# A hybrid decoder step on eight cores: the chunk inverse kept as two blocks of 64 columns, state products per head, and a reordered last phase

## Chip, cores and metric

The kernel runs on all 8 cores of one Trainium2 chip; the same program runs on every core with its own inputs, and no core talks to another. The metric is the device time of the slowest core, in microseconds (us). TensorE is called PE here, its weight loads PEld, VectorE DVE, ScalarE ACT, GpSimd POOL and the queue that issues the DMAs SP.

## The reference, cut to what matters

One layer of a decoder on a prompt of 2048 tokens and 8 samples of 8 tokens, width 1024. After an RMS norm and one projection, twelve heads of width 64 run a delta rule with a data-dependent decay, beside them a small pooling mixer; both are gated, merged and projected, and a SwiGLU of width 2816 follows.

```python
def step(s, inp):                                  # per token and head
    r_t, w_t, k_t, v_t, kk_t, a_t = inp
    sa = jnp.einsum('bhvk,bhk->bhv', s, -kk_t)
    s = (s * w_t[:, :, None, :] + sa[..., None] * (kk_t * a_t)[:, :, None, :]
         + v_t[..., None] * k_t[:, :, None, :])
    return s, jnp.einsum('bhvk,bhk->bhv', s, r_t)
...
x = x + _rmsnorm(merged @ w_out, g_mix_post)
h = _rmsnorm(x, g_ffn_pre)
gt, up = jnp.split(h @ w_ffn_in, 2, axis=-1)
x = x + _rmsnorm((jax.nn.silu(gt) * up) @ w_ffn_out, g_ffn_post)
```

## The kernel before

Each core owns 256 tokens of the prompt and one sample, but carries the recurrence through all tokens in front of its own (padded to 2048), so all cores do the same work. There are three phases, one after the other, each with its own buffers and semaphores. Every engine runs its program in the written order; the order is made by hand, and the engines meet only at semaphores.

**Phase a** (to 428 us) computes the projection in three products per weight slab (high by high, high by low, low by high part) and writes it to DRAM.

**Phase b** (432 to 1373 us) goes through the tokens in chunks of 128, one chunk per turn of `body(t, u, n)`. Turns 0 to 13 need only the state ("early"), turns 14 and 15 are the core's own tokens ("full"), turn 16 is the sample with n = 8, and turn 17 only finishes. In turn t the chunk t gets its matrices and its inverse, while the chunk q = t - 1 is solved and its state is taken on. For every head the recurrence inside a chunk needs the inverse of a unit triangular 128x128 matrix `ph + pl`. On PE a turn goes: `inner` (L1316, L1317) and transposes of v, keys and betas (L1095); the matrices of the chunk, `be` and `ke` times `ar` (L1150 in early turns, L1144 and L1145 in full ones), contracted over 64 rows, even heads on the upper and odd heads on the lower half of the array; `solve` (L1328) among them; the transposes L1174 of the first guess; `states` (L1349, L1350) for q, two heads per 128x128 product of which only the two diagonal quarters are read. Then come the levels. DVE meanwhile masks the matrices by predicated copies (L925, L926), forms `ph` (L932) and for the third group the first guess (L936); POOL forms it for the first two (L685) and the low part `pl` (L721).

**The levels** double the size of the inverted diagonal blocks: from 2 to 4, up to 64, in levels 0 to 4, and level 5 joins the two blocks of 64. The twelve heads go in three groups g of four. A level of a group is: `first_product` (PE, L1282, `ph` times the inverse `t16`, into `pB`), a mask on DVE (L955, 128x512 into `x16`), `second_products` (PE, L1294 gives the new inverse, L1300 its transpose, into a pair of banks of `pA` or `pC`), and copies back to SBUF: ACT copies the inverse of every group (L785) and the transpose of groups 0 and 2 (L789), DVE the transpose of group 1 (L959). `first_product` of group 2 stands at the head of the next level, ahead of `second_products` of group 0, and waits there for the copy of the level before. Level 5 works on 64x64 quarters only (L1280, L952); dummy products `keep_clock` (L1090) stand among them. Inside the levels stand the head of the next chunk (`head_sums`, L1240 and L1244, after level 3's group 1) and `take_state` (L1026) after level 0 on DVE. A residual step in higher precision (L1307 to L1309, L974), the last product L1224 and L983 close the turn.

**Phase c** (1377 us to the end) computes outputs of 264 tokens transposed: 8 slabs of branch products, 8 of `w_out`, 44 of the SwiGLU's first matrix and 16 of its second. For each slab SP loads 512 KB (four raw buffers), ACT rounds it to the high part (L1481) and DVE forms the low part (L1525), both into three split buffers (`NSPLIT`). Between `w_out` and the SwiGLU stand two norms in a row: sums by PE (L1621), a power by POOL, a diagonal by DVE and its spread by PE (L1625), then per block of 128 channels DVE scales (L1553) and adds the residual (L1557), ACT squares, DVE adds up; a second sum, power and spread; and DVE scales again (L1588), ACT and DVE split (L1506, L1590). Only then the first SwiGLU product starts.

## Time and profile before

| | us |
|---|---|
| median of 3 runs (lowest to highest) | 1692.78 (1687.45 to 1693.79) |
| the profiled execution, its own time | 1690.14 |
| its span, slowest core (core 2) | 1688.3 |
| spans of the eight cores | 1662.8 to 1688.3 |
| PE busy in the span | 1449.0 (86%) |
| DVE busy | 1015.8 (60%) |
| ACT busy | 667.7 (40%) |
| POOL busy | 387.7 (23%) |

A matmul record holds the time from its start to the end of its result, so dense products overlap in it, and "x4" with one duration is a run of four records. Products of 32-bit data have two records each. "Idle before <-X" names what ended the wait of that engine. The granted clock is a share of 2.4 GHz and has two levels, 0.5 and 1.

### The profile page before, as it was taken

To read this page: it belongs to the slowest core of one execution; us is meant where nothing else is said; L and a number is where in the kernel's file an instruction comes from. 1 tells how busy PE (TensorE), PEld (TensorE's weight loads), DVE (VectorE), ACT (ScalarE), POOL (GpSimd) and SP (SyncE) were. 2 spreads that over 40 slices of the span, in tenths; PEclk is the share of its full clock that TensorE was granted. 3 is DMA by queue.
4 is the path that set the end of the run, shared out by engine and by line. 5 is a ranking of instruction groups with operands and counts; after the bars stand their busy time and mean duration, and the time that the engine had idled before them with its cause. 6 is when DMAs were issued, how large, how long until landed. Compare 5 with 4: busy or idle time off the path is not lost. (4 is left out here: it accounts for less than half of the span.)

```text
span 1688.3 us, 31516 instructions; the slowest of 8 cores (1662.8 to 1688.3 us)
## 1 busy us (share of the span) xinstructions
PE 1449.0 (86%) x12857; PEld 1326.8 (79%) x12857; DVE 1015.8 (60%) x2006; ACT 667.7 (40%) x1266; POOL 387.7 (23%) x298
## 2 busy tenths in 40 slices
PE   6989999999488889888898888988778738599996
PEld 6989999999477777777777777776667428599996
DVE  5745555793367766777777776776552126655544
ACT  4111101232255555666655555564251103344441
POOL 2000000473123332323333332332422210000000
PEclk8989999999689999999999999999985559799998
DMA  5522122274400000000000000110000136245551
GB/s 171 179 70 73 55 69 72 81 194 116 114 14 21 22 22 22 22 22 2 22 22 22 22 22 22 32 35 3 6 26 2 31 107 230 87 141 184 191 193 55
DMA packets 87917, 117.88 MB, mean 70 GB/s; under 512 B 15392, under 2 KB 71200, under 8 KB 87648
## 3 DMA queue, kind: packets, MB, share of 16 engines
q1 hardware_dynamic: 87776, 115.88, 22.7%
q8 instruction: 104, 1.70, 0.4%
q14 instruction: 37, 0.30, 0.1%
HBM read 95.09 MB, written 20.77 MB: 69 GB/s over the span
## 5 line engine op out<-in xcount | busy, mean ns | idle before, releaser
L63 PE MATMUL a_pp<-a_xh,a_wh 128*128 128x384 f32 (+2 forms) x824 | 265.4, 322 | 13.6 <-DVE a_wl L182 10.6
L64 PE MATMUL a_pp<-a_xl,a_wh 128*128 128x384 f32 (+2 forms) x824 | 263.7, 320 | 0.0
L65 PE MATMUL a_pp<-a_xh,a_wl 128*128 128x384 f32 (+2 forms) x824 | 263.7, 320 | 0.0
L955 DVE TENSOR_TENSOR b_x<-b_pB,b_lvl 128x512 f16<-128x512 f32 (+1 forms) x246 | 157.7, 674 | 72.8 <-PE b_pB L1282 71.3
L63 PEld LDWEIGHTS a_pp<-a_xh,a_wh 128*128 128x128 f32 x824 | 160.6, 195 | 14.6 <-issue 11.3
L64 PEld LDWEIGHTS a_pp<-a_xl,a_wh 128*128 128x128 f32 x824 | 160.6, 195 | 0.0
L65 PEld LDWEIGHTS a_pp<-a_xh,a_wl 128*128 128x128 f32 x824 | 160.2, 194 | 0.0
L1525 DVE TENSOR_TENSOR c_wl<-c_wraw,c_wh 128x1024 fp32r<-128x1024 f32 (+1 forms) x76 | 99.5, 1310 | 87.8 <-ACT c_wh L1481 87.8
L1282 PE MATMUL b_pB<-b_t,b_ph 128*128 128x128 f16 (+1 forms) x984 | 92.2, 218 | 46.9 <-DVE b_x L955 25.3
L1282 PEld LDWEIGHTS b_pB<-b_t,b_ph 128*128 128x128 f16 (+1 forms) x984 | 59.2, 96 | 75.7 <-DVE b_x L955 38.9
L785 ACT ACTIVATE b_t<-b_pA 128x512 f16<-128x512 f32 (+1 forms) x147 | 80.9, 550 | 68.7 <-PE b_pA L1294 65.4
L785 ACT ACTIVATE b_t<-b_pC 128x512 f16<-128x512 f32 (+1 forms) x147 | 85.3, 580 | 57.1 <-PE b_pC L1294 57.1
L1481 ACT ACTIVATE c_wh<-c_wraw 128x1024 fp32r<-128x1024 f32 (+1 forms) x76 | 85.1, 1119 | 33.6 <-DMA c_wraw<-in_w_branch 19.7
L364 DVE SCALAR_TENSOR_TENSOR a_out<-a_dif,a_mu,a_raw 128x384 f32<-128x384 f32 (+2 forms) x85 | 76.1, 895 | 28.0 <-DMA s_fm<-a_out 19.8
L182 POOL TENSOR_TENSOR a_wl<-a_wraw,a_wh 128x1024 fp32r<-128x1024 f32 x29 | 72.4, 2514 | 50.0 <-ACT a_wh L178 50.0
L716 POOL TENSOR_TENSOR b_rn<-b_rn,b_mhalf 128x12 f32<-128x12 f32 (+1 forms) x17 | 38.5, 2267 | 192.1 <-DVE b_rn L994 192.1
L685 POOL TENSOR_TENSOR b_tt<-b_ph,b_w 128x512 f16<-128x512 f16 (+1 forms) x34 | 37.6, 1108 | 146.2 <-DVE b_ph L932 146.2
L1473 POOL TENSOR_TENSOR c_rstd<-c_rstd,c_mhalf 128x3 f32<-128x3 f32 x3 | 2.6, 852 | 294.8 <-DVE c_rstd L1542 294.8
L852 ACT ACTIVATE b_xu<-b_pD 128x768 f32<-128x768 f32 (+1 forms) x34 | 27.5, 810 | 103.6 <-PE b_pD L1328 72.7
L249 POOL TENSOR_TENSOR a_rstd<-a_rstd,a_mhalf 128x3 f32<-128x3 f32 x6 | 5.9, 991 | 271.0 <-DVE a_rstd L321 271.0
L178 ACT ACTIVATE a_wh<-a_wraw 128x1024 fp32r<-128x1024 f32 x38 | 39.4, 1055 | 72.3 <-DMA a_wraw<-in_w_in 63.6
L974 DVE TENSOR_TENSOR b_x<-b_pB,b_ident 128x512 f16<-128x512 f32 (+1 forms) x51 | 33.3, 661 | 57.2 <-PE b_pB L1309 57.1
(274 smaller groups left out, 4138.2 us busy)
## 6 DMA issues: line engine op xcount, KB each, us to landing
c_wraw<-in_w_ffn_in SPq DMA_DIRECT2D x44, 512.0 KB, 3.5
a_wraw<-in_w_in SPq DMA_DIRECT2D x38, 512.0 KB, 4.6
b_fm<-s_fm SPq DMA_DIRECT2D x14, 832.0 KB, 5.7
c_wraw<-in_w_ffn_out SPq DMA_DIRECT2D x16, 704.0 KB, 4.6
s_fm<-a_out SPq DMA_DIRECT2D x52, 192.0 KB, 1.9
a_xraw<-in_xT SPq DMA_DIRECT2D x16, 384.0 KB, 5.8
s_fm<-a_out SPq DMA_DIRECT2D x33, 128.0 KB, 1.7
c_wraw<-in_w_branch SPq DMA_DIRECT2D x8, 512.0 KB, 10.6
```

The source lines that it names most:

```text
L63: pe.matmul(out, lhs[0], rhs[0], start=first, stop=False)
L64: pe.matmul(out, lhs[0], rhs[1], start=False, stop=False)
L65: return pe.matmul(out, lhs[1], rhs[0], start=False, stop=last)
L178: act.activation(slot(i)[0], wraw[:, i % NWRAW], ACT.Copy).then_inc(wh_done, 1)
L182: eng.tensor_tensor(slot(i)[1], wraw[:, i % NWRAW], slot(i)[0].bitcast(F32), ALU.subtract).then_inc(sem, 1)
L364: dve.scalar_tensor_tensor(out[:, b, 0:w], dif[:, 0:w], mu[:, s:s + 1], raw[:, b, 1:1 + w], ALU.mult, ALU.add).then_inc(mixed_done, 1)
L716: pool.tensor_tensor(rn[0:n, 1], rn[0:n, 0], mhalf[0:n], ALU.pow).then_inc(S["rn"], 1)
L785: act.activation(dst, src, ACT.Copy).then_inc(S["tc"], 1)
L955: dve.tensor_tensor(x16[0:n, hs, 0:n], bank(pB, g % 2, n), lb, ALU.mult).then_inc(S["xm"], 1)
L1282: mm = pe.matmul(o[0:n, 0:n], ph[0:n, k, 0:n], t16[0:n, k, 0:n], start=True, stop=True)
L1481: act.activation(wh[:, i % NSPLIT, 0:width(i)], wraw[:, i % NRAW, 0:width(i)], ACT.Copy).then_inc(wh_done, 1)
L1525: dve.tensor_tensor(wl[:, i % NSPLIT, 0:width(i)], wraw[:, i % NRAW, 0:width(i)], wh[:, i % NSPLIT, 0:width(i)].bitcast(F32), ALU.subtract ...
```

## The change

Three things change.

**The inverse.** In levels 0 to 4 the two 64x64 diagonal blocks of a head are kept on 64 columns, the upper block on partitions 0 to 63 and the lower on 64 to 127, in `inv64`, with the inverse and its transpose side by side. First and second products become two products of 64x64 each instead of one of 128x128, and all second products of a group signal once, after the last. The mask on DVE is 128x256. One copy by ACT takes inverse and transpose together (128x512); DVE copies nothing in these levels. After level 4 two copies per group (64 partitions x 512) place the blocks in the full layout `inv`, which is cleared once at the start. The first guess is formed by two instructions of 64x256 per group, on POOL with a wait after each. Level 5 is unchanged but for its operands. The second products wait for the copy four groups back.

**Matrices and states.** The products L1150, L1144 and L1145 are issued for two heads in turn, so that neighbours use different halves of the array's rows. The two heads' semaphores come together, and a pair from the fifth head on waits for the masks of both heads four back. `states` computes one 64x64 product per head and operand in place of one 128x128 for two heads.

**Phase c.** Five split buffers in place of three; ACT and DVE split the next slab ahead of the merge's own rounding. The residual adds move to POOL. The SwiGLU's input is no longer scaled by the norm's row: ACT and DVE split `x` times the gain at once (into the memory of `o`), and the row multiplies the products afterwards (two more DVE operations for each of the 22 blocks). The second norm's sums (now over two blocks, 12 records in place of 6) and its spread stand behind the second and third SwiGLU slab on PE. One Silu is run ahead of the phase.

```diff
-        lvl, w1 = m.sb("lvl", [P, 5, P]), m.sb("w1", [P, P])
+        lvl, w1 = m.sb("lvl", [P, 5, HB]), m.sb("w1", [P, HB])
...
-        t16, tt16, x16 = (m.sb(x, [P, H, P], F16) for x in ("t16", "tt16", "x16"))
+        inv = m.sb("inv", [P, 3, 2, 4, P], F16)
+        inv64 = m.sb("inv64", [P, 3, 2, 4, HB], F16)
+        x16, x64 = m.sb("x16", [P, H, P], F16), m.sb("x64", [P, H, HB], F16)
...
+        def first64(g, n):
+            return pB[0:n, g % 2, 0:256].rearrange("p (h t) -> p h t", h=4)[:, :, 0:min(n, HB)]
...
+            i = 3 * l + g
+            return (pC, pA)[i % 2][0:n, i // 2 % 2].rearrange("p (w h t) -> p w h t", w=2, h=4)[:, :, :, 0:min(n, HB)]
...
-                pool.tensor_tensor(tt16[0:n, hs, 0:n], ph[0:n, hs, 0:n], w1[0:n, None, 0:n].broadcast_to([n, 4, n]), ALU.mult).then_inc(S["t2t"], 1)
+                w = min(n, HB)
+                for i, r in enumerate(blocks(n)):
+                    pool.tensor_tensor(inv64[r, g, 1, :, 0:w], ph[r, hs, r], w1[r, None, 0:w].broadcast_to([w, 4, w]), ALU.mult).then_inc(S["t2t"], 1)
+                    pool.wait_ge(S["t2t"], done(4 * t + len(blocks(n)) * g + i))
...
+                        act.activation(inv64[0:n, g, 0, :, 0:min(n, HB)], bank64(g, n), ACT.Copy).then_inc(S["t2s"], 1)
...
+                            if joins(l):
+                                src, dst = joined(g)
+                                act.activation(dst, src, ACT.Copy).then_inc(S["tc"], 1)
+                                if g in ACT_TTC:
+                                    act.wait_ge(S["tpt"], done(3 * t + g))
+                                    src, dst = joined_transpose(g)
+                                    act.activation(dst, src, ACT.Copy).then_inc(S["ttc"], 1)
+                            elif last64(l, n):
+                                for r in blocks(n):
+                                    ins = act.activation(inv[r, g, :, :, r], second64(l, g, P)[r, :, :, 0:min(n, HB)], ACT.Copy)
+                                ins.then_inc(S["tc"], 1)
+                            else:
+                                act.activation(inv64[0:n, g, :, :, 0:min(n, HB)], second64(l, g, n), ACT.Copy).then_inc(S["tc"], 1)
...
+            dve.memset(inv[:], 0.0).then_inc(S["zeroed"], 1)
...
+                                lb = lvl[0:n, l, None, 0:w].broadcast_to([n, 4, w])
+                                dve.tensor_tensor(x64[0:n, hs, 0:w], first64(g, n), lb, ALU.mult).then_inc(S["xm"], 1)
...
+                    for h0 in range(0, steps(t), 2):
...
+                        pair_of_heads = [(h, (pA, pA, pB, pB)[h % 4][0:n, h % 2]) for h in (h0, h0 + 1)]
...
+                            for w, keys in enumerate((be, ke)):
+                                for h, p in pair_of_heads:
+                                    o = p.rearrange("p (w a t) -> p w a t", w=2, a=2)
+                                    mm = pe.matmul(o[:, w, :, 0:n], keys[q_(h), h // 2, 0:n], ar[q_(h), u, h // 2, :, 0:n], start=True, stop=True)
+                                    if w == 1:
+                                        mm.then_inc(S["ah"], 1)
...
+                                    b = h0 // 2 * 2 + i
+                                    for h, p in pair_of_heads:
+                                        mm = pe.matmul(p[:, (2 * w + i) * P:(2 * w + i + 1) * P], keys[q_(h), b], ar[q_(h), u, b, 0], start=True, stop=True)
+                                        if w == i == 1:
+                                            mm.then_inc(S["ah"], 1)
...
+                        for r in blocks(n):
+                            mm = pe.matmul(first64(g, P)[r, h, 0:w], ph[r, k, r], inv64[r, g, 0, h, 0:w], start=True, stop=True)
...
+                if 3 * l + g >= 4:
+                    pe.wait_ge(S["tc"], done(lix(t, l, g) - 4))
+                o, w = second64(l, g, P), min(n, HB)
+                for h in range(4):
+                    for r in blocks(n):
+                        pe.matmul(o[r, 0, h, 0:w], inv64[r, g, 1, h, 0:w], x64[r, 4 * g + h, 0:w], start=True, stop=True)
+                        mm = pe.matmul(o[r, 1, h, 0:w], x64[r, 4 * g + h, 0:w], inv64[r, g, 1, h, 0:w], start=True, stop=True)
+                mm.then_inc(S["tp"], 1)
...
+            def join(t, g):
+                pe.wait_ge(S["tc"], done(lix(t, 5, g) - 2))
+                if g == 2:
+                    join_wait(pe, t, 0)
                 for h in range(4):
                     k = 4 * g + h
-                    mm = pe.matmul(bank(p, 0, P)[rows, h, cols], tt16[rows, k, rows], x16[rows, k, cols], start=True, stop=True)
+                    mm = pe.matmul(bank(pair(g), 0, P)[low, h, top], tt16(k)[low, low], x16[low, k, top], start=True, stop=True)
                 mm.then_inc(S["tp"], 1)
-                if before[0] >= 0:
-                    ttc_wait(pe, t, *before)
                 for h in range(4):
                     k = 4 * g + h
-                    mm = pe.matmul(bank(p, 1, P)[cols, h, rows], x16[rows, k, cols], tt16[rows, k, rows], start=True, stop=True)
+                    mm = pe.matmul(bank(pair(g), 1, P)[top, h, low], x16[low, k, top], tt16(k)[low, low], start=True, stop=True)
...
-                    o, cols = blk(pD, b), slice(b * P, b * P + P)
-                    pe.matmul(o, bet[0:n, u2, cols], xu[0:n, 1, cols], start=True, stop=False)
-                    mm = pe.matmul(o, ket[0:n, u2, cols], vt[0:n, u2, cols], start=False, stop=True)
+                    o, cols = blk(pD, b), (hc(2 * b), hc(2 * b + 1))
+                    for r, c in zip((top, low), cols):
+                        pe.matmul(o[r, r], bet[0:n, u2, c], xu[0:n, 1, c], start=True, stop=False)
+                    for r, c in zip((top, low), cols):
+                        mm = pe.matmul(o[r, r], ket[0:n, u2, c], vt[0:n, u2, c], start=False, stop=True)
...
-NRAW, NSPLIT = 4, 3
+NRAW, NSPLIT = 4, 5
...
+        hT = o
+        sq8 = gate
...
+            def add_residual(r):
+                for c in range(KB):
+                    pool.wait_ge(yn_done, done(KB * r + c))
+                    pool.tensor_tensor(x[:, c], x[:, c], y[:, c], ALU.add).then_inc(x1_done, 1)
+            power(0)
+            pool.wait_ge(x_in, landed(0))
+            add_residual(0)
+            power(1)
+            power(2)
+            add_residual(1)
...
+            act.activation(warm[:], ones[:], ACT.Silu)
...
+                act.activation(hT[:, c, 0], x[:, c], ACT.Copy, scale=gffn[:, c:c + 1]).then_inc(hh_done, 1)
+                act.activation(sq8[:, c], x[:, c], ACT.Square).then_inc(xsq_done, 1)
...
+                hi_w(FFN0 + 2 * f + NSPLIT)
+                act.wait_ge(z_done, done(f))
                 act.wait_ge(gu_done, done(f - 2))
-                act.wait_ge(slab_done, done(FFN0 + 2 * f))
-                act.activation(sg[:, f % 2], pa[:, f % 2, 0:TO], ACT.Silu).then_inc(silu_done, 1)
-                hi_w(FFN0 + 2 * f + NSPLIT)
+                act.activation(sg[:, f % 2], zf[:, f % 2], ACT.Silu).then_inc(silu_done, 1)
...
+                if r == 1:
+                    dve.tensor_copy(row1[:], prow[:, 0:TO]).then_inc(row_kept, 1)
...
+            def scaled_y(c, gain):
+                dve.scalar_tensor_tensor(y[:, c], y[:, c], gain[:, c:c + 1], prow[:, 0:TO], ALU.mult, ALU.mult).then_inc(yn_done, 1)
+            def lo_h(c):
+                dve.wait_ge(hh_done, done(c))
+                dve.scalar_tensor_tensor(hT[:, c, 1], x[:, c], gffn[:, c:c + 1], hT[:, c, 0].bitcast(F32), ALU.mult, ALU.subtract).then_inc(hl_done, 1)
+            def fold():
+                dve.wait_ge(xsq_done, done(KB - 1))
+                for i, w in enumerate((4, 2)):
+                    dve.tensor_tensor(sq8[:, 0:w], sq8[:, 0:w], sq8[:, w:2 * w], ALU.add).then_inc(fold_done, 1)
+                    dve.wait_ge(fold_done, done(i))
             for i in range(NSPLIT):
                 lo_w(i)
...
+                scaled_y(c, gpost)
+                if c > 1:
+                    lo_h(c - 2)
+            lo_h(KB - 2)
+            lo_h(KB - 1)
+            fold()
             mean_row(1)
-            for c in range(KB):
-
-                dve.wait_ge(hh_done, done(c - 2))
-                dve.scalar_tensor_tensor(mf[:, c % 2], x[:, c], gffn[:, c:c + 1], prow[:, 0:TO], ALU.mult, ALU.mult).then_inc(hf_done, 1)
-                dve.wait_ge(hh_done, done(c))
...
+                dve.tensor_tensor(zf[:, f % 2], pa[:, f % 2, 0:TO], row1[:], ALU.mult).then_inc(z_done, 1)
...
+                dve.tensor_tensor(mf[:, f % 2], pb[:, f % 2, 0:TO], row1[:], ALU.mult).then_inc(zu_done, 1)
...
+                dve.tensor_tensor(mf[:, f % 2], sg[:, f % 2], mf[:, f % 2], ALU.mult).then_inc(gu_done, 1)
+                lo_w(FFN0 + 2 * f + 1 + NSPLIT)
...
+                    if (f, half) == (0, 1):
+                        sums(1)
+                    if (f, half) == (1, 0):
+                        spread(1)
```

## Rows read from the trace of the kernel before

**Rows 1.** Windows, core 2: span, then busy PE, PEld, DVE, ACT, POOL; clock; DMA; GB/s.

```profile
...
513.50:564.00 50.50, 45.15 (x492) 39.70 (x492) 34.09 (x66) 27.60 (x57) 15.66 (x11) 0.96 0.08 18
...
705.90:753.10 47.20, 41.91 (x483) 36.42 (x482) 34.07 (x66) 27.43 (x58) 15.66 (x11) 1.00 0.07 20
...
1448.50:1480.70 32.20, 13.39 (x49) 10.40 (x50) 19.01 (x54) 8.38 (x19) 1.71 (x2) 0.57 0.11 33
...
```

**Rows 2.** The same view of core 0, one turn.

```profile
...
563.90:612.80 48.90, 43.55 (x493) 38.12 (x493) 34.06 (x65) 27.54 (x58) 15.76 (x11) 0.99 0.07 19
...
```

**Rows 3.** Timeline of VectorE, one early turn: start us, us, what, idle before.

```profile
...
710.18 0.44 DVE L925 COPY_PREDICATED b_lT<-b_mask,b_pA 128x256 f32<-128x256 uint32 x1 [3.35 <-issue]
...
715.84 0.06 DVE L917 MEMSET b_pace<- 128x1 f32 x1 [1.28 <-PE b_pA L1150]
...
717.33 1.25 DVE L932 TENSOR_TENSOR b_ph<-b_lT,b_ident 128x512 f16<-128x512 f32 x1
...
720.03 1.89 DVE L955 TENSOR_TENSOR b_x<-b_pB,b_lvl 128x512 f16<-128x512 f32 x3 [0.72 <-PE b_pB L1282]
...
722.71 1.10 DVE L1026 TENSOR_TENSOR b_st<-b_sc,b_pD 64x384 f32<-64x384 f32 x2
...
757.45 0.44 DVE L925 COPY_PREDICATED b_lT<-b_mask,b_pA 128x256 f32<-128x256 uint32 x1 [3.43 <-issue]
...
```

**Rows 4.** Timeline of TensorE, same turn.

```profile
...
708.98 0.71 PE L1150 MATMUL b_pA<-b_ar,b_be 64*128 64x128 f32 x4
...
711.73 2.89 PE L1328 MATMUL b_pD<-b_xu,b_tt 128*128 128x64 f32 x24
...
716.65 0.44 PE L1349 MATMUL b_pD<-b_xu,b_bet 128*128 128x128 f32 x2
...
719.38 0.39 PE L1174 MATMUL b_pC<-b_ident,b_tt 128*128 128x128 f16 x4
...
720.78 0.40 PE L1282 MATMUL b_pB<-b_t,b_ph 128*128 128x128 f16 x4 [0.56 <-DVE b_x L955]
...
724.60 0.40 PE L1282 MATMUL b_pB<-b_t,b_ph 128*128 128x128 f16 x4 [1.06 <-DVE b_x L955]
...
726.98 0.87 PE L1282 MATMUL b_pB<-b_t,b_ph 128*128 128x128 f16 x8
...
727.69 0.39 PE L1294 MATMUL b_pC<-b_x,b_tt 128*128 128x128 f16 x4
...
728.85 0.38 PE L1282 MATMUL b_pB<-b_t,b_ph 128*128 128x128 f16 x4
...
729.83 0.87 PE L1282 MATMUL b_pB<-b_t,b_ph 128*128 128x128 f16 x8
...
```

**Rows 5.** Timeline of ScalarE, third level of the same turn.

```profile
...
728.11 0.60 ACT L785 ACTIVATE b_t<-b_pC 128x512 f16<-128x512 f32 x1 [0.30 <-PE b_pC L1294]
...
729.56 0.62 ACT L785 ACTIVATE b_t<-b_pC 128x512 f16<-128x512 f32 x1
...
```

**Rows 6.** Timeline of TensorE, the join of that turn.

```profile
...
738.96 0.28 PE L1280 MATMUL b_pB<-b_t,b_ph 64*64 64x64 f16 x4 [0.21 <-DVE b_x L952]
...
739.08 0.19 PE L1294 MATMUL b_pA<-b_x,b_tt 64*64 64x64 f16 x1
...
739.18 0.22 PE L1300 MATMUL b_pA<-b_tt,b_x 64*64 64x64 f16 x2
...
```

**Rows 7.** Timelines of POOL and TensorE, and a DMA row of the page.

```profile
...
723.90 0.84 POOL L691 TENSOR_TENSOR b_st<-b_st,b_ep 128x384 f32<-128x384 f32 x1 [3.57 <-DVE b_st L1026]
...
1453.29 1.74 PE L1625 MATMUL c_prow<-c_diag,c_ones_row 128*128 128x128 f32 x6 [2.85 <-DVE c_diag L1546]
...
1470.67 0.56 PE L63 MATMUL c_pa<-c_hT,c_wh 128*128 128x264 f32 x1 [1.59 <-DVE c_hT L1590]
...
1480.67 0.42 PE L63 MATMUL c_pb<-c_hT,c_wh 128*128 128x264 f32 x1
...
c_wraw<-in_w_branch SPq DMA_DIRECT2D x8, 512.0 KB, 10.6
...
```

More of the change, by code:

```diff
@@ L1201, in body @@
                                 head_rates(t + 1)
-                    for g in range(3):
-                        ttc_wait(pe, t, levels(n)[-1], g)
+                    for g in range(3 if n == P else 0):
+                        join_wait(pe, t, g)
                     pe.wait_ge(S["tc"], done(lix(t, levels(n)[-1], 2)))
@@ L1279, in first_product @@
                     if joins(l):
-                        mm = pe.matmul(o[low, top], ph[top, k, low], t16[top, k, top], start=True, stop=True)
+                        mm = pe.matmul(o[low, top], ph[top, k, low], t16(k)[top, top], start=True, stop=True)
                     else:
-                        mm = pe.matmul(o[0:n, 0:n], ph[0:n, k, 0:n], t16[0:n, k, 0:n], start=True, stop=True)
+                        w = min(n, HB)
+                        for r in blocks(n):
+                            mm = pe.matmul(first64(g, P)[r, h, 0:w], ph[r, k, r], inv64[r, g, 0, h, 0:w], start=True, stop=True)
@@ new lines, in second_products @@
+                for h in range(4):
+                    for r in blocks(n):
+                        pe.matmul(o[r, 0, h, 0:w], inv64[r, g, 1, h, 0:w], x64[r, 4 * g + h, 0:w], start=True, stop=True)
[5 more added lines that the diff above has]
+                    join_wait(pe, t, 0)
@@ L1397, in phase_c @@
         acc = m.sb("acc", [P, TO])
+        row1 = m.sb("row1", [P, TO])
         sg = m.sb("sg", [P, 2, TO])
@@ L1616, in product, with sums, spread @@
                 return mm
-            def row(r):
-                pe.wait_ge(acc_done, done(KB * (r + 1) - 1))
-                for a, (t, w) in enumerate(tiles):
-                    mm = pe.matmul(pst[0:w, a:a + 1], acc[:, t:t + w], ones[:], start=True, stop=True)
+            def sums(r):
+                if r == 1:
+                    pe.wait_ge(fold_done, done(1))
+                    for a, (t, w) in enumerate(tiles):
+                        for k in range(2):
+                            mm = pe.matmul(pst[0:w, a:a + 1], sq8[:, k, t:t + w], ones[:], start=k == 0, stop=k == 1)
+                else:
+                    pe.wait_ge(acc_done, done(KB * (r // 2 + 1) - 1))
+                    for a, (t, w) in enumerate(tiles):
+                        mm = pe.matmul(pst[0:w, a:a + 1], acc[:, t:t + w], ones[:], start=True, stop=True)
                 mm.then_inc(ss_done, 1)
+            def spread(r):
                 pe.wait_ge(diag_done, done(r))
@@ L1639, in _ @@
                 product(py[:, c % 2, 0:TO], i, mT, range(KB), True, True, ml_done if c == 0 else None).then_inc(slab_done, 1)
-            row(0)
-            row(1)
+            sums(0)
+            spread(0)
             for f in range(FB):
@@ L1651, in _ @@
                     pe.wait_ge(wl_done, done(i))
-                    pe.wait_ge(sq_done, done(2 * KB + c - 2))
+                    pe.wait_ge(sq_done, done(KB + c - 2))
                     product(py[:, c % 2, 0:TO], i, gT, range(half * KH, half * KH + KH), half == 0, half == 1,
                             gl_done if c == 0 else None).then_inc(slab_done, 1)
-            row(2)
+            sums(2)
+            spread(2)
     return m.sems, m.held
```

153 lines of the change are left out of this document (65 added, 88 removed).

## Prediction

> **What bounds the kernel now.** I first read the windows of core 2, the slowest. A steady early turn of phase b takes 47.2 us, and no engine is busy all through it: PE 41.9, DVE 34.1, ACT 27.4 [rows 1]. The same mask starts at 710.18 and at 757.45, so a turn is 47.27 us, and 13 such turns (1 to 13) are 615 us of the span [rows 3]. Then the timelines of one turn. Its first part is PE's: products, `solve`, matrices and `states` run without a gap, and the first products of the levels stand behind them [rows 4]. From there to the join it is a ring of waits, in which each engine is free for a while and none can start earlier. Take group 2 in the third level: the run of 8 at 726.98 ends with its four first products, ACT copies group 0 at 728.11 and group 2 at 729.56, and the next run of 8 is at 729.83, 2.85 us later [rows 4, 5]. The reader is to see that the ring passes through PE four times and ACT twice, and not through DVE's copy. In phase c, between the last `w_out` product and the end of the first SwiGLU slab, 32.2 us pass with PE busy for 13.4 and the clock at 0.57 [rows 1].
>
> **The levels.** The ring from one first product of group 2 to the next now is: 4 products at 0.056 (0.22, plus 0.02), second products to their end 0.39, gap 0.03, copy of group 0 0.60, gap 0.14, first products of group 0 0.28, second products 0.38, gap 0.05, copy of group 2 0.62, gap 0.12; sum 2.85 [rows 4, 5]. The change turns 4 products of 128 columns into 8 of 64, and in the second products 4 before the first signal into 16 before the only one. What counts is the spacing of 64-wide products on different parts of the array. The join shows both cases: four in the same part take 0.28 us with a first one of 0.19, so 0.029 apart; eight in two parts start between 739.08 and about 739.21, so 0.017 apart, with starts of L1300 between those of L1294 [rows 6]. The new upper and lower blocks are in different parts, so I take 0.017 and keep 0.029 as the bound. Then 8 first products take 0.14 and 16 second products 0.26 + 0.17 = 0.43, and the ring is 0.14 + 0.43 + 0.03 + 0.60 + 0.14 + 0.16 + 0.43 + 0.05 + 0.61 + 0.12 = 2.71. DVE's mask at half width and ACT's dropped copies are off this ring and give nothing in it: two of ACT's five copies per level go, two fifths of its work there, for 0.14 us.
>
> Where DVE was late more goes. From the first to the second level the ring takes 3.82 (720.78 to 724.60), because DVE does three masks, its copy and then `take_state`, from 722.71 on, 1.10, ahead of the next mask [rows 3, 4]. At half width a mask should take about the 0.44 of a 128x256 predicated copy, and the copy is gone, so the ring of 2.71 binds there: 1.1 saved. Second to fourth level: 2 x 0.14 = 0.3. The fourth ring holds `head_sums`, which stays: 0.1. The fifth level loses: two copies per group where group 1 and the ring had one; ACT's copies are 0.48 apart (three from 728.11 to 729.56), and six in place of the five now, with the last one's group two copies long, put the join 0.6 later [rows 5]. Sum 1.1 + 0.3 + 0.1 - 0.6 = 0.9 per turn.
>
> **The front of the turn.** Matrices: records of one half of the rows run about 0.137 apart, four heads take 2.75 us (708.98 to 711.73) as 20 such steps for 32 records, because the halves overlap only at the seams; alternating makes it 16 steps, 2.2 us, and the last two heads 8 steps in place of 12 [rows 4]. That is 1.1 us of PE. DVE waits 1.28 us at 715.84 for those two heads; it gets them 0.6 earlier, and is then the one that is late: masks, `ph` (1.25 beside POOL's work, where three masks of its width take 1.89, 0.63 each), first guess [rows 3]. `states` takes 2.73 us (716.65 to 719.38) [rows 4]: 24 products of half the columns in two column halves, 1.4 if they overlap as in the join and 2.7 if not; I take 1.4, which puts PE ahead of DVE, so the first levels start 0.6 earlier by DVE. POOL's first guess as two instructions with a wait may take 0.2 to 0.4 more per group; it delays PE to about 716.3, where `states` covers it; without the overlap of `states` the gain at the front would be 0.4. The first guess's transposes, ACT's copy and DVE's mask at half width bring the first group-2 product another 0.3 forward. Sum 0.9.
>
> So 1.8 us per early turn, 13 times 23.4. Turn 0 has no `solve` and no `states`: 1.0. Turn 14 has `states` alone on the path: 1.8 + 1.4 = 3.2. Turn 15 waits for the norm of turn 14's output and gains less: 1.5. Turn 16, with n = 8: 0.3. Clearing `inv` is DVE work while the first DMAs are awaited: 0. Phase b: 29.4 us.
>
> **Phase c.** The spread of the first norm ends at 1453.29 + 1.74 = 1455.0, and now the first SwiGLU product starts at 1470.67 and its slab ends at 1480.67 [rows 7]. After the change the first block needs, from 1455.0, DVE 0.48, an add by POOL (0.84 for 384 columns, so some 0.65 for 264), ACT 0.4, DVE 0.4 and gaps: a product at 1457.4. DVE then has two operations per block, some 0.9, ACT two, POOL one; 7 more blocks reach 1463.7 and the slab ends at 1464.4: 16.3 saved. If DVE slows beside POOL as `ph` does (1.25 for 0.63 [rows 3]), its second operation costs 0.35 more per block, 2.8 in all. The moved sums (12 records, 1.5) and spread (0.9) now stop PE between slabs, and the third block pair waits once for the row's products, 0.5. Net 13.4. The final adds overlap DVE's scaling: 0.8. The start of the phase loses: with five split buffers but four raw ones, ACT and DVE split slab 4 before the first merge, its load can only be issued when slab 0 is split, and a branch slab takes 10.6 us from issue to landing. I put the first merge some 6 later than now, when it stands right behind slab 0 [rows 7]. DVE's work per slab (a split of some 1.2 and four operations of 0.4) is then some 3.0 us, less than the stretch of a slab now, so it catches up; I take 1.6 as what is left of the delay at the last merge, between 0 and 6. Phase c: 13.4 + 0.8 - 1.6 = 12.6. In the SwiGLU DVE's 44 more operations of 0.4 find room, as DVE is busy for 60% of the span: 0.
>
> **Sum.** 29.4 + 12.6 = 42.0. The profiled execution took 1690.1 (span 1688.3), so 1648.1; the median of the runs is 2.7 above it, which gives 1651 us.
>
> **Rivals.** *The clock falls in the levels.* With the products overlapped, PE is busy for a smaller share of each ring, and stretches at 1.2 GHz cost: the turn from 513.5 to 564.0 took 50.5 us at a mean clock of 0.96 against 47.2 at 1.00, and one of core 0 took 48.9 at 0.99 [rows 1, 2]. For it: the turns' ends already fall now and then. Against: the same levels are followed by `head_sums` and dummy products. At 1.7 once a turn the gain of a turn is all but gone: 1651 + 15 x 1.7 = 1676. At 3.3: 1651 + 49 = 1700. It decides from one fall per turn. *The products do not overlap* (the slower side). If products on the two diagonal quarters keep 0.029, 16 second products end after 0.65, the ring is 3.37, the levels after the first lose 0.5 each and the last two 1.7, against 1.1 gained at the front and the first level: 1.6 lost per turn. Over 16 turns 26 us, less 12.6 from phase c: 1706. It decides from a spacing of about 0.026. Against it stands the join [rows 6], though there the two parts share their rows. The join's starts also speak against a rule of the Trainium skill (TensorE: Matmul & The Clock Gate, back-to-back issue gap), by which starts of small products are never under about 25 ns apart; by that floor, as an estimate from the page, the time would be 1688, since a turn would lose 0.5. *The levels keep their length*, another wait taking the place of the removed ones (ACT's order, or a copy four groups back): 1.0 less per turn, 1666. *Phase c gives half back* by DVE and POOL hindering each other: 1657.
>
> **How the numbers follow.** Forecast 0.55, own range 1639 to 1663 (a turn's gain 1.3 to 2.3, phase c 8 to 15). Levels unchanged (1666) 0.10, phase c half (1657) 0.04, clock at the lower price (1676) 0.12, at the higher (1700) 0.08, the page's floor (1688) 0.03, no overlap (1706) 0.08. The range 1636 to 1690 holds the first four and the floor, 0.84. A measurement of this kernel can tell some 0.5%, 8.5 us, from no change: below 1684 lie 0.81; 1688 and 1700 are within it, 0.11; 1706 is slower, 0.08.
>
> **What would show it.** Starts of the mask on `ar` 45.5 us apart in early turns; runs of 64x64 products 0.017 apart; 2.7 us from ring to ring; DVE's wait before the fifth head gone and its work up to the first guess unbroken; the first SwiGLU product some 2.4 us behind the spread; clock 1.00 in turns 1 to 13. Turns of 47 us or more with the clock at 1.00 would speak for no overlap, and with it below 1.00 for the fall. It would be wrong as a whole if the first group's copy no longer sets the ring.

## The result, and the profile after

The changed kernel takes 1785.14 us (median of 4 runs, 1770.92 to 1817.32) against 1693.06: a ratio of 1.0523, 95% interval 1.0457 to 1.059. It is slower, where 1651 us was forecast. (The 1817.32 is an execution in which one die ran slow; such executions enter no ratio here.) The profiled execution took 1785.52 us; its slowest core is 7. Where the 95.0 us between the slowest spans (1783.3 and 1688.3) arise, by the starts of the mask on `ar` (L931; L908 in the kernel before) and the first and last products: until turn 0 -0.9, turn 0 +8.4, turns 1 to 13 +110.8, turns 14 and 15 +6.4, turn 16 to the end of phase b -12.8, up to phase c -0.1, phase c -16.8. So the loss is in the turns, and phase c gained as it should. (Of the 12.8, 7.3 belong to core 2 of before, whose turn 16 took 101.6 us; on five cores of the kernel before it took 94.3 or 94.4, and after the change it is 88.8 or 88.9 on all eight.)

The windows of one turn after the change, core 7, by stage: up to the first product of the levels; levels up to the first product of the fifth one (level 4), group 0; from there to that of group 1, which holds `head_sums`; the rest of the fifth level and the join, up to the residual; the rest. Columns: span, then busy PE, PEld, DVE, ACT, POOL, then granted clock.

```profile
976.80:991.50 14.70, 11.21 (x169) 10.45 (x169) 10.50 (x25) 4.50 (x7) 6.69 (x7) 1.00 0.24 59
991.50:1003.80 12.30, 8.83 (x280) 7.95 (x281) 6.71 (x16) 6.34 (x13) 3.73 (x3) 0.52 0.01 3
1003.80:1010.00 6.20, 6.17 (x40) 4.45 (x41) 0.74 (x2) 0.37 (x1) 0.00 (x0) 0.50 0.00 0
1010.00:1021.20 11.20, 8.57 (x129) 5.66 (x124) 3.56 (x9) 6.73 (x13) 2.27 (x1) 0.58 0.01 1
1021.20:1031.40 10.20, 8.61 (x97) 7.86 (x97) 7.34 (x11) 6.48 (x18) 3.45 (x2) 1.00 0.01 2
976.80:1031.40 54.60, 43.40 (x699) 36.36 (x698) 28.84 (x62) 24.42 (x51) 16.14 (x13) 0.75 0.07 17
```

The second to fourth of these stages in the kernel before, core 2:

```profile
719.60:731.70 12.10, 9.49 (x139) 7.75 (x137) 10.67 (x18) 9.16 (x19) 4.46 (x4) 1.00 0.01 1
731.70:735.10 3.40, 3.39 (x29) 2.78 (x30) 2.35 (x4) 0.87 (x3) 0.00 (x0) 1.00 0.01 2
735.10:742.90 7.80, 6.71 (x90) 4.83 (x88) 4.76 (x10) 6.09 (x13) 2.27 (x1) 1.00 0.01 2
```

The turn is 54.6 us with a mean clock of 0.75, where before it was 47.2 at 1.00 [rows 1]. The clock falls to 1.2 GHz as the levels begin and stays there for 27.3 us, half of every turn; DVE and ACT are less busy than before (28.8 for 34.1, 24.4 for 27.4), as the change intends, and that buys nothing. The third row is the plainest: it is nearly all `head_sums`, the same 16 records as before on a full PE, which take 5.4 us for 2.7, and the stage takes 6.2 for 3.4. Ahead of it the levels, with products half as wide, take 12.3 for 12.1.

The timelines of PE, DVE and POOL at the end of the first stage:

```profile
987.44 1.34 DVE L955 TENSOR_TENSOR b_ph<-b_lT,b_ident 128x512 f16<-128x512 f32 x1
988.82 2.55 DVE L960 TENSOR_TENSOR b_inv<-b_ph,b_w 64x256 f16<-64x256 f16 x2
...
```

```profile
987.08 4.01 POOL L736 TENSOR_TENSOR b_pl<-b_lT,b_ph 128x512 f16<-128x512 f32 x3
```

```profile
991.42 0.31 PE L1206 MATMUL b_pC<-b_ident,b_inv 64*64 64x64 f16 x8 [2.51 <-DVE b_inv L960]
991.57 0.42 PE L1317 MATMUL b_pB<-b_inv,b_ph 64*64 64x64 f16 x16
992.38 0.42 PE L1317 MATMUL b_pB<-b_inv,b_ph 64*64 64x64 f16 x8 [0.39 <-DVE b_x L981]
992.61 0.24 PE L1327 MATMUL b_pC<-b_x,b_inv 64*64 64x64 f16 x2
992.66 0.24 PE L1328 MATMUL b_pC<-b_inv,b_x 64*64 64x64 f16 x2
```

PE is early now and waits 2.51 us for DVE, whose first guess for group 2 takes 2.55 us in two operations of 64 rows, beside POOL's `pl`. And the pace of the products shows the clock: 16 first products start within 0.22 us; one microsecond later, at half the clock, the pairs of second products start 0.05 apart (0.03 at 2.4 GHz, in `pool_later` below). Last, ACT in the fifth level, where three groups need two copies each:

```profile
1012.01 1.19 ACT L808 ACTIVATE b_inv<-b_pC 64x512 f16<-64x512 f32 x2 [0.43 <-PE b_pC L1328]
1013.23 1.19 ACT L808 ACTIVATE b_inv<-b_pA 64x512 f16<-64x512 f32 x2
1014.45 1.19 ACT L808 ACTIVATE b_inv<-b_pC 64x512 f16<-64x512 f32 x2
```

In phase c, PE's rows that answer to [rows 7]:

```profile
1564.54 1.75 PE L1709 MATMUL c_prow<-c_diag,c_ones_row 128*128 128x128 f32 x6 [2.85 <-DVE c_diag L1609]
...
1569.54 0.56 PE L63 MATMUL c_pa<-c_o,c_wh 128*128 128x264 f32 x1 [3.25 <-DVE c_o L1623]
```

The first SwiGLU product comes 3.25 us behind the spread, where it came 15.6 us behind it; 2.4 was forecast. That slab ends 9.8 us after the spread, for 25.6.

### The profile page after: what moved, and what is told of

Its sections match the earlier page's. It is cut to its first block and busy times, and to the rows that moved or that the text cites. A ratio compares the mean times of both kernels' runs of the same rounds, so it can differ in the third digit from the quotient of the medians.

```text
span 1783.3 us, 38377 instructions; the slowest of 8 cores (1755.8 to 1783.3 us)
## 1 busy us (share of the span) xinstructions
PE 1457.3 (82%) x16343; PEld 1313.6 (74%) x16343; DVE 933.7 (52%) x1956; ACT 621.9 (35%) x1151; POOL 407.0 (23%) x346
## 5 line engine op out<-in xcount | busy, mean ns | idle before, releaser
L63 PE MATMUL a_pp<-a_xh,a_wh 128*128 128x384 f32 (+2 forms) x824 | 264.2, 321 | 17.1 <-DVE a_wl L182 12.2
L981 DVE TENSOR_TENSOR b_x<-b_pB,b_lvl 128x256 f16<-128x256 f32 (+1 forms) x246 | 101.3, 418 | 215.8 <-PE b_pB L1317 214.9
L63 PEld LDWEIGHTS a_pp<-a_xh,a_wh 128*128 128x128 f32 x824 | 159.2, 193 | 18.5 <-issue 12.3
L1317 PE MATMUL b_pB<-b_inv,b_ph 64*64 64x64 f16 (+1 forms) x1944 | 94.1, 229 | 67.0 <-DVE b_x L981 41.0
L1317 PEld LDWEIGHTS b_pB<-b_inv,b_ph 64*64 64x64 f16 (+1 forms) x1944 | 71.7, 138 | 82.8 <-DVE b_x L981 51.6
L811 ACT ACTIVATE b_inv<-b_pA 128x512 f16<-128x512 f32 (+1 forms) x97 | 57.4, 592 | 132.1 <-PE b_pA L1328 132.1
L63 PE MATMUL c_pa<-c_o,c_wh 128*128 128x264 f32 x224 | 67.9, 303 | 26.4 <-DMA c_o<-s_o 18.1
L811 ACT ACTIVATE b_inv<-b_pC 128x512 f16<-128x512 f32 (+1 forms) x98 | 57.6, 588 | 69.4 <-PE b_pC L1328 69.4
L699 POOL TENSOR_TENSOR b_inv<-b_ph,b_w 64x256 f16<-64x256 f16 (+1 forms) x66 | 43.3, 656 | 154.9 <-DVE b_ph L955 152.2
L1328 PE MATMUL b_pC<-b_inv,b_x 64*64 64x64 f16 x1036 | 71.8, 228 | 0.0
L1327 PE MATMUL b_pC<-b_x,b_inv 64*64 64x64 f16 x1036 | 71.6, 229 | 0.0
L723 POOL TENSOR_TENSOR b_km<-b_km,b_fm 128x768 f32<-128x768 f32 (+1 forms) x17 | 29.4, 1727 | 178.9 <-ACT b_km L859 178.9
```

Source lines behind the costliest of these rows:

```text
L63: pe.matmul(out, lhs[0], rhs[0], start=first, stop=False)
L811: act.activation(inv64[0:n, g, :, :, 0:min(n, HB)], second64(l, g, n), ACT.Copy).then_inc(S["tc"], 1)
L981: dve.tensor_tensor(x64[0:n, hs, 0:w], first64(g, n), lb, ALU.mult).then_inc(S["xm"], 1)
L1317: mm = pe.matmul(first64(g, P)[r, h, 0:w], ph[r, k, r], inv64[r, g, 0, h, 0:w], start=True, stop=True)
L1327: pe.matmul(o[r, 0, h, 0:w], inv64[r, g, 1, h, 0:w], x64[r, 4 * g + h, 0:w], start=True, stop=True)
L1328: mm = pe.matmul(o[r, 1, h, 0:w], x64[r, 4 * g + h, 0:w], inv64[r, g, 1, h, 0:w], start=True, stop=True)
```

## Experiments

One table serves them all: stages of one early turn in us, without a fall of the clock where the kernel has such turns, by the starts on PE's timeline (the levels' first product; that of the fifth level, group 0; of the fifth level, group 1; the residual's; the turn's end), and the ratio of the times.

```
kernel          front  levels  head_sums  join  rest   turn  clock  ratio  interval
before           13.7    12.1        3.4   7.8  10.2   47.2   1.00
changed          14.8    12.3        6.2  11.1  10.2   54.6   0.75  1.052  1.046-1.059
phase_c_only                       (turns as before)                0.991  0.988-0.993
front_only       13.5    12.1        3.4   7.8  10.3   47.1   1.00  0.990  0.988-0.993
inverse_only     16.1    12.1        6.1  12.2  11.5   58.0   0.74  1.087  1.085-1.090
clock_held                 (turns too unlike)          54.6   0.84  1.037  1.034-1.040
held_more        14.8    10.7        3.4   9.5  10.2   48.5   1.00  1.001  0.999-1.003
pool_later       12.6    11.1        6.2  11.1  10.3   51.2   0.80  1.028  1.023-1.032
held_pool        13.6    10.7        3.3   9.5  10.2   47.3   1.00  0.985  0.982-0.988
front_c_pool     12.5    12.2        3.4   7.8  10.3   46.1   1.00  0.974  0.971-0.976
held_split       12.6    10.6        3.3   8.3  10.2   45.0   1.00  0.967  0.964-0.970
```

**The parts alone.** `phase_c_only` has phases a and b of before and phase c of after.

> Phases a and b as in the kernel before, phase c as changed. From the traces of the two kernels: from the first branch product to the end 298.4 us before and 281.6 after, 16.8 less. If phase c is a part by itself, the time is 1690 - 16.8 = 1673 us, ratio 0.990. If phase c gained only because it was entered in another clock state, the gain is under 8 us, 1682 or more.

1673.59 us, ratio 0.9905. The whole difference, 17 us, is as expected, but phase c itself gives less of it: from its first product to the end the median core takes 285.0 us, before 297.4, so 12.4; the rest is the tail of phase b, which is the same code and fell well on the slowest core. The part's new cost sits where PE waits for slab 0 to be merged. PE, ACT and DVE there:

```profile
1403.12 0.56 PE L63 MATMUL c_pa<-c_o,c_wh 128*128 128x264 f32 x1 [10.15 <-DVE c_mf L1601]
```

```profile
1399.44 1.06 ACT L1501 ACTIVATE c_wh<-c_wraw 128x1024 fp32r<-128x1024 f32 x1 [3.55 <-DMA c_wraw<-in_w_branch]
```

```profile
1400.53 1.22 DVE L1544 TENSOR_TENSOR c_wl<-c_wraw,c_wh 128x1024 fp32r<-128x1024 f32 x1 [3.38 <-ACT c_wh L1501]
1401.67 0.42 DVE L1597 TENSOR_TENSOR c_mf<-c_gate,c_pa 128x264 f32<-128x264 f32 x1
```

The first merge stands behind the split of the fifth slab, whose load waits for one of four raw buffers; PE has no bank for slab 2 and waits 10.15 us.

`front_only` puts two pieces into the kernel before, here in outline:

```diff
-for h in range(steps(t)):            # both matrices of head h, then the next head
+for h0 in range(0, steps(t), 2):     # be of h0 and h0+1, then ke of h0 and h0+1
-    pe.matmul(o, bet[.., 128 cols], xu[.., 128 cols])
+    pe.matmul(o[r, r], bet[.., 64 cols], xu[.., 64 cols])   # per head
```

> The kernel before with two edits of phase b alone: matrices of two heads interleaved, states per head. Theory (the clock falls because the levels' products have half the columns): the levels are untouched, so the granted clock stays 1.00 in the early turns; a turn is 46.4 us for 47.2, since the last two heads' matrices come 0.76 earlier; with the tail 1690 - 10 - 3 to 12 = 1668 to 1677 us, ratio about 0.99. Rival (the clock falls because the front, with states halved, no longer fills the stretch ahead of the levels): turns of 50 us or more at a mean clock under 0.95, slower than before, 1735 us or more.

1675.12 us, ratio 0.990. Two windows of core 2, a turn without a fall and one with:

```profile
743.50:790.50 47.00, 39.78 (x508) 33.95 (x507) 34.53 (x65) 27.61 (x58) 16.10 (x11) 1.00 0.07 20
837.60:885.40 47.80, 41.08 (x509) 35.45 (x507) 34.62 (x65) 27.76 (x58) 16.10 (x11) 0.96 0.07 19
```

A turn gains 0.3 (median of those without a fall, 47.06 for 47.35), not 0.8. DVE gets the last two heads 0.76 earlier (its wait is 0.52 for 1.28 [rows 3]), but its `ph` and first guess take 0.90 and 1.53, 0.69 each being the time when POOL is still (`front_c_pool`). More than half of the 17 us comes from the end of phase b: turns 14 and 15, with the states alone on the path, take 129.8 to 134.2 us on the eight cores, before 135.3 to 137.8, and the slowest core has a turn 16 of 95.2 for the 101.6 of core 2 before. So the time fell into the expected range, but not for the reason given. And the clock, never below 1.00 in turns 2 to 13 of core 2 before, falls some 15.1 us into five of them, just inside the levels, for 3.4 us each. The changed kernel, with the same matrices and states and the new levels, falls at the same place and stays down for 27.3 us.

`inverse_only` is the complement: the new inverse in the kernel before, with the old matrices, states and phase c.

> The kernel before with the inverse alone changed (blocks of 64 on 64 columns, one copy, first guess in two parts); matrices, states and phase c as before. Theory (the levels' own products let the clock fall): mean clock of an early turn about 0.75 and turns of 54 to 56 us, 1690 + 13 x 7.4 + 5 = 1791 us, ratio 1.06. Rival (it needs the thinner front too): clock 1.00 in the early turns, turns of 46.5 to 48.5 us, 1680 to 1705 us, ratio 0.99 to 1.01.

1837.23 us, turns of 58.0 at 0.74. With the front as thick as ever, the clock still falls as the levels begin, so a thinner front is not needed for it; the size was missed, 1791 being expected. PE does wait here too, 1.32 us for DVE's first guess just ahead of the levels, so this run doesn't tell the wait from the thin products; `pool_later` does. It is worse than the joined change, which has its front 1.3 us shorter and stands at 1.2 GHz for 27.3 us of a turn, where this kernel does for 30.7, in two stretches.

**Holding the clock.** `clock_held` adds to the changed kernel

```diff
+def hold_clock(t, l, g, k):                  # a bank whose last reader is done
+    i = 3 * l + g
+    if i >= 3:
+        pe.wait_ge(S["tc"], done(lix(t, l, g) - 3))
+    for _ in range(k):
+        pe.matmul((pC, pA)[(i + 1) % 2][:, (i + 1) // 2 % 2], ident16[:], zeros[:], ...)
```

once behind the second products of group 1 and twice behind the next first products of group 1.

> The changed kernel with dummy products of 512 columns in the levels, into banks that are free: one behind the second products of group 1, two behind the next level's first products of group 1. They stand where PE waits for ACT's copy. Theory (all of the loss is the clock): clock 1.00 in the early turns; of the 7.4 us that a turn lost, 2.8 (mixed and head_sums) and 3.4 (join) come back whole, and the levels give 1.9 more, so 46.5 us per turn; 1690 - 9 - 12 - 17 = 1652 us, ratio 0.977. Rival (another wait of the new levels costs it too): clock 1.00 and turns still of 49 us or more, 1690 us or more. If the dummies do not hold the clock, turns stay over 52 us with the clock below 0.85, and nothing is told apart.

1754.54 us, the third case: the dummies don't hold the clock. The turn in the table is 54.6 still, at 0.84; the 96 turns 1 to 12 of the eight cores have a median of 53.5 at a mean clock of 0.87. The clock holds in the middle levels and falls 1.8 us into the first ones, in the join and in the turn's tail. Useful is what a stretch at 1.00 shows: first products of group 2 at 24.63 and 27.35 us of the turn, a ring of 2.72. `held_more` has 6 dummies behind the states, 2 and 3 per level, and 4, 3 and 4 around the fifth level and the join.

> clock_held kept the clock in the middle levels only: there its ring from one first product of group 2 to the next is 2.72 us (24.63 to 27.35 of a turn), the 2.71 of the prediction, but the clock fell in the wait ahead of the first products and in the join, and turns stayed at 54.6 us. Now the changed kernel with more dummies of 512 columns: 6 behind the states, 2 and 3 per level where there were 1 and 2, and 3, 4 and 4 around the fifth level and the join. Theory (all of the loss but the 1.1 us at the front is the clock): clock 1.00 in the early turns, 46.6 us per turn, 1652 us, ratio 0.977. Rival (the dummies themselves or another wait hold the turn): clock 1.00 and turns over 49 us.

1692.45 us, ratio 1.0013 (0.9993 to 1.0032). Its windows on core 2, stage by stage as above:

```profile
806.60:821.40 14.80, 12.70 (x178) 11.03 (x178) 10.58 (x25) 4.56 (x7) 6.69 (x7) 1.00 0.24 60
821.40:832.10 10.70, 10.30 (x297) 6.46 (x296) 6.48 (x16) 6.33 (x13) 3.73 (x3) 1.00 0.01 3
832.10:835.50 3.40, 3.40 (x43) 2.54 (x44) 0.91 (x2) 0.38 (x1) 0.00 (x0) 1.00 0.00 0
835.50:845.00 9.50, 9.32 (x143) 5.30 (x137) 3.56 (x9) 6.74 (x13) 2.27 (x1) 1.00 0.01 2
845.00:855.10 10.10, 8.52 (x96) 7.77 (x96) 7.61 (x10) 6.45 (x17) 3.45 (x2) 1.00 0.01 2
```

The clock is 1.00 and the turn 48.5 (of the 96 turns 1 to 12 of the eight cores, 35 still have a short fall, which costs 1.7 us in the median). So of the 7.4 us that a turn lost, 6.1 were the clock: 2.8 in the stage of `head_sums`, 1.6 each in the levels and the join. It is a lower bound, as the dummies cost time of their own: with fewer of them (`held_tuned` below) the levels take 10.4. The remaining 1.3 are not, and the expectation of 46.6 was wrong: levels -1.4, but front +1.1 and join +1.7. ACT's six copies of 0.6 stand in a row, so the join's first products are 1.23 apart, 2.46 from the first to the third, for 1.47 before.

**POOL beside DVE.** `pool_later` lets POOL wait with `pl` until the first guess is made:

```diff
 def low_part(t, g, n):
-    pool.wait_ge(S["pht"], done(3 * t + g))
+    pool.wait_ge(S["t2u"], done(t))
```

> The changed kernel with one edit: POOL's three subtractions for pl start only when DVE has made the first guess of group 2, so that they no longer run beside DVE's ph and first guess. Theory of the front (DVE is slowed by POOL on whatever port they share): ph of group 2 goes from 1.34 to 0.7 us and the two first-guess operations from 2.55 to about 0.9, and the wait of PE ahead of the first products from 2.6 to about 0.3. Rival (64-partition operations are that slow by themselves): 2.5 us again. Clock: if the levels' thin products alone let it fall, turns are still 52 to 54.6 us at 0.75, about 1750 to 1785; if the wait at the front was the trigger, the clock is 1.00 and a turn 44.5 us, about 1630.

1741.41 us, ratio 1.0278. DVE, POOL and PE at the end of the front, core 2:

```profile
784.58 0.69 DVE L955 TENSOR_TENSOR b_ph<-b_lT,b_ident 128x512 f16<-128x512 f32 x1
785.31 0.85 DVE L960 TENSOR_TENSOR b_inv<-b_ph,b_w 64x256 f16<-64x256 f16 x2
```

```profile
786.31 3.38 POOL L736 TENSOR_TENSOR b_pl<-b_lT,b_ph 128x512 f16<-128x512 f32 x3 [2.16 <-DVE b_inv L960]
```

```profile
786.22 0.31 PE L1206 MATMUL b_pC<-b_ident,b_inv 64*64 64x64 f16 x8 [0.15 <-DVE b_inv L960]
786.36 0.42 PE L1317 MATMUL b_pB<-b_inv,b_ph 64*64 64x64 f16 x16
...
788.53 0.31 PE L1317 MATMUL b_pB<-b_inv,b_ph 64*64 64x64 f16 x8 [0.54 <-ACT b_inv L811]
...
791.22 0.31 PE L1317 MATMUL b_pB<-b_inv,b_ph 64*64 64x64 f16 x8 [0.52 <-ACT b_inv L811]
```

Same instructions, 1.54 us for 3.89: that POOL was the cause is shown. The Trainium skill (SBUF — State Buffer, Who interferes with whom) says that of an operation of GpSimd and one of DVE that reads two tensors of SBUF, the one issued first has the shared pair of ports for the whole instruction and the other is blocked; the trace agrees as far as it goes: side by side DVE's three operations take 3.89 us and POOL's three 4.01, apart 1.54 and 3.38. Which of them is held up by the order of issue, no run here shows. The windows before and behind the fall, with PE's busy time in the second column:

```profile
786.40:792.40 6.00, 3.62 (x168) 3.15 (x162) 4.17 (x10) 3.71 (x7) 5.83 (x6) 1.00 0.01 3
792.40:797.40 5.00, 3.61 (x112) 3.29 (x112) 2.45 (x7) 2.59 (x7) 1.14 (x1) 0.50 0.02 3
```

And the first 6 us of the levels in `front_c_pool`, core 6:

```profile
756.80:762.80 6.00, 4.12 (x66) 3.49 (x64) 5.38 (x9) 3.54 (x7) 4.88 (x5) 1.00 0.00 0
```

This separates the two explanations of the fall. PE no longer waits ahead of the levels, runs them at 2.4 GHz for 6 us (the ring from 788.53 to 791.22 is 2.69), with no wait above 0.54 us, and the clock falls all the same, in each of the 96 turns. So the long wait is not needed. That it is the new inverse, `front_c_pool` below shows: it is this kernel with the old inverse, and its clock never falls inside the levels in turns 1 to 12 (its few falls begin at the turn's end). PE was busy for 3.6 us of the 6 ahead of the fall, and there for 4.1. Whether that share counts, or the width of the products, the runs don't tell. The turn is 51.2 at 0.80, a little less than the 52 to 54.6 expected. The Trainium skill (TensorE: Matmul & The Clock Gate, A second HAM failure mode: psum-queue depth-cycling) tells of a kernel whose frequent short idles between groups of products make the clock swing; this trace agrees, with one fall per turn, and the price, from `held_more`, is 6.1 us in a turn of 47.

`held_pool` joins it with `held_more`; `front_c_pool` is `pool_later` with the old inverse, everything else kept.

> held_more with the edit of pool_later. If both theories hold: clock 1.00, turns of 46.6 - 2.3 = 44.3 us, 1652 - 16 x 2.3 = 1615 us, ratio 0.955. If POOL's delay only moves the bound to the chain of ACT and PE behind it: 45.5 us, about 1635.

> A version without the new inverse: the kernel before with the front (two heads interleaved, states per head), phase c as changed, and POOL's pl behind the first guess. front_only showed turns of 47.0 us at clock 1.00 and 47.6 with one short fall, its DVE ph at 0.90 and first guess at 1.53. If DVE gets back to 0.69 for both, a turn is 46.0 us and has no fall: 1675 - 17 - 13 x 1.3 = 1641 us, ratio 0.971. If the earlier levels let the clock fall in more turns, 1655 or more.

1666.13 us (0.985) and 1648.67 us (0.974). `held_pool` reaches neither of its two prices: the clock holds (a fall in 6 of 96 turns), but a turn is 47.3 us: DVE is done 12.25 us into it, but the six dummies keep PE until 13.48. `front_c_pool` lands where it should, at 46.0 us a turn, with the clock below 1.00 in 12 of 96; its time is 8 us above the forecast.

**Two repairs.** `held_tuned` has fewer dummies (1, 1, 1, 2, 2, 2), `held_split` moves the lower blocks' copies of the fifth level to DVE, here in outline:

```diff
-for r in blocks(n): ins = act.activation(inv[r, g, :, :, r], second64(l, g, P)[r], ACT.Copy)
+act.activation(inv[top, g, :, :, top], second64(4, g, P)[top], ACT.Copy)     # ACT
+dve.tensor_copy(inv[low, g, :, :, low], second64(4, g, P)[low])              # DVE
```

> held_more gave clock 1.00 and turns of 48.5 us, held_pool 47.3, not 46.6 and 44.3. In held_pool DVE has finished the first guess 12.25 us into a turn, but PE reads it only at 13.48, behind the six dummies that follow the states. The same kernel with fewer dummies (1, 1, 1, 2, 2, 2 for 6, 2, 3, 4, 3, 4). If the dummies stood in the way: first products at 12.7 for 13.6, turns of 46.3 us, about 1650 us, ratio 0.975, clock still 1.00. If the fewer dummies don't hold the clock: turns over 47 us and falls in most of them.

> held_tuned, and the fifth level's copies shared: ACT copies the upper blocks, DVE the lower ones. In held_pool ACT's six copies take 3.6 us in a row, the join's first products stand at 30.79, 32.04 and 33.25 of a turn, 1.23 apart, where the kernel before has 1.47 from the first to the third. Theory (ACT's last copies are what the join lost): first to third join product 1.3 to 1.5 for 2.46, the first one 0.5 earlier, turns of 44.8 us, about 1628 us, ratio 0.962. Rival (DVE is late in its turn, or the join waits for head_sums): turns within 0.4 of held_tuned.

`held_tuned` takes 1658.92 us (0.9795, 0.976 to 0.983): first products at 12.6 as expected and turns of 45.7 to 46.5 where the clock holds, but it falls in 53 of 96, and the median turn is 46.9. Its fifth level and join take 9.3 us still, so the dummies, now half as many there, were not what lengthened them. `held_split`, with the same dummies, takes 1636.96 us. Its ACT and DVE in the fifth level:

```profile
805.22 0.59 ACT L808 ACTIVATE b_inv<-b_pC 64x512 f16<-64x512 f32 x1
805.72 0.58 ACT L808 ACTIVATE b_inv<-b_pA 64x512 f16<-64x512 f32 x1
806.64 0.59 ACT L808 ACTIVATE b_inv<-b_pC 64x512 f16<-64x512 f32 x1 [0.34 <-PE b_pC L1360]
```

```profile
805.41 0.69 DVE L1030 CAST b_inv<-b_pC 64x512 f16<-64x512 f32 x1
...
806.93 0.69 DVE L1030 CAST b_inv<-b_pA 64x512 f16<-64x512 f32 x1
...
807.88 0.69 DVE L1030 CAST b_inv<-b_pC 64x512 f16<-64x512 f32 x1
```

ACT's three copies are done in 2.0 us, where six in a row took 3.6; the stage of the join is 8.3 for 9.3 and the median turn without a fall 44.9, 2.4 under the kernel before. In 41 of 96 turns the clock still falls, and the mean of them all is 45.6: some 10 us over 13 turns are left there (45.6 - 44.9, 13 times); more dummies in this version weren't tried.

> front_c_pool with three dummies of 512 columns between the last products of groups 1 and 2, where PE waits 1.5 us and the remaining falls of front_c_pool begin (each cost 3.3 us in one turn of two of the three cores looked at). Turns stay at 46.0 us at clock 1.00 on all cores, 1645 us, ratio 0.972. Rival (the wait is set by PE after all): 46.5 us per turn and 1653 or more.

> front_c_pool with the states' products of whole blocks as before: what the halved states are worth once DVE is early. Whole, they take 2.75 us from 10.39, so the transposes of group 2 wait until 13.1 for 12.24: 0.9 us per turn lost, 46.9 us, 1649 + 16 x 0.9 = 1663 us. If the halved states cost clock (front_only has falls in the window right behind them, the kernel before has none), part of it comes back: 1655 to 1660.

`front_c_fill` takes 1646.25 us (0.970, 0.966 to 0.975). All its cores hold the clock in turns 1 to 13 and take 599.7 to 600.3 us for them, for 599.8 to 603.6 in `front_c_pool`. The intervals of it and of `held_split` overlap, so the two best versions, one with the old inverse and one with the new, are not told apart. `states_whole` gave no ratio; its median turn at clock 1.00 is 46.75, 0.7 more than with halved states, with the transposes of group 2 at 13.0 for 12.2. So halving the states is worth 0.7 a turn once DVE is early; where POOL keeps DVE late, it and the interleaved matrices together gave 0.3 (`front_only`).

## Why the prediction was wrong

- **The clock**, the step that failed. The forecast let it stay at 1.00 in turns 1 to 13; it is 0.75. The rival *the clock falls in the levels* named the mechanism, its cause (PE busy for a smaller share of each ring) and its place, at a chance of 0.20 for both prices. But it took its price from falls of one or two short stretches, 1.7 or 3.3 us a turn, because the kernel before shows no others. Here the clock stays down through the levels, `head_sums` and the join, 27.3 us a turn. `held_more` against the changed kernel prices it at 6.1 us a turn. The bound should have been a turn whose levels and join run wholly at 1.2 GHz. The argument against it, that `head_sums` and dummies follow, was wrong as well: in the stage of `head_sums` PE is busy for 6.17 of 6.20 us and the clock does not rise. With the old levels behind the same matrices and states it came back after 3.4 us (`front_only`), so the new levels keep it down; why it stays down beyond them is open.
- **Spacing and ring.** Right: 0.015 between first products (0.017 taken), and a ring of 2.69 in `pool_later` (2.71). No overlap, the slower rival, did not happen; neither did the floor of 25 ns, which the Trainium skill (TensorE: Matmul & The Clock Gate, Back-to-back issue gap) states and which the row of 16 products in 0.42 us speaks against.
- **The levels up to the fifth**: 1.5 saved was forecast, 1.4 measured (`held_more`, 10.7 for 12.1).
- **The fifth level and join**: 0.6 lost was forecast, 1.7 measured (1.5 in the median turn). The step took ACT's copies at 0.48 us apart and so added little more than one of them. The two copies of a group stand 0.6 apart, all six in a row, and every group's join waits for its own two: 1.23 from group to group.
- **The front**: 0.9 gained was forecast, 1.1 lost. Matrices and states shrank at least as priced: 32 matrices start within 1.78 us (2.2 taken), and all products of `states` within 1.40 (1.4 taken). But this made DVE early enough to collide with POOL's `pl`. The row of `ph` at 1.25 [rows 3] had shown it, and the prediction even named it beside POOL's work; it costed that stall as fixed and the second operation not at all.
- **Phase c**: 12.6 forecast, 12.4 measured on the median core of `phase_c_only` (14.1 in the changed kernel itself). Inside it, errors partly cancel, which is luck. On core 2 of `phase_c_only`, where the phase gives 11.1, the branch slabs lose 8.2 where 1.6 was taken (0 to 6 was the bound), `w_out` gives 3.3 back, the norm's interlude gains 15.0 where 13.4 was taken, and the end 0.9 for 0.8.
- **The ends of phase b**: turn 16 gained 5.5 on the typical core for the 0.3 forecast, and 7.3 of chance on the slowest one. The 5.5 seems to go with the halved states: the turn takes 93.6 us or more in `inverse_only` and 93.8 or more in `states_whole`, but 88.8 to 89.8 on five cores of `front_c_pool` and 94.5 on the other three. Turn 0 lost 8.4 and turns 14 and 15 6.4 where 5.7 was to be gained, with the clock lower there too (0.65 for 0.82 in turn 0, 0.72 for 0.88 in the other two).

With the clock mostly held, the change as made comes to 1692 us (`held_more`), phase b's loss against phase c's gain; with the front and the last copies mended too, and fewer dummies, it is 1637 (`held_split`).

## What to carry to other kernels

Before making TensorE's work thinner, ask what holds the clock: here the levels' products were the load that kept it at 2.4 GHz, and dummies in the waits had to take their place. Price such a fall by the whole stretch that could run slow, not by the short falls that the old kernel shows. When an engine gets early, look at what it now runs beside, and move the work that has slack. Where a chain's last step changes form (one copy into two), take the copies at the pace that they have in a row, for every group.

## What the runs showed of the hardware

- What fills PE's waits decided the clock: the same levels have turns of 54.6 us at 0.75 or of 48.5 at 1.00, depending on dummies that carry nothing.
- How long a fall lasts depends on what follows: 3.4 us with the old levels (`front_only`), 27.3 in the changed kernel, through a stage with PE busy for 6.17 of 6.20 us.
- The fall needs no long idle: in `pool_later` PE never waited above 0.54 us in the 6 us that led to it.
- Holding is sharp: `held_tuned` and `held_split`, with one or two dummies at each place where `held_pool` has two to six, have a fall in 53 and 41 of 96 turns, `held_pool` in 6.
- Products of 64x64 on the two diagonal quarters start 0.015 apart at 2.4 GHz; 16 of them take 0.42 us.
- Two operations of DVE on 64x256 f16 took 0.85 us alone and 2.55 beside POOL's subtractions.
